# DMA transposes issued by SyncE, and for more chunks: the fourth hidden chunk of every MLP group is no longer computed turned

### What is the reference?

```python
def sq_relu_mlp(h, w1, w2):                # layers 0 and 1: w1 2048 x 8192, w2 8192 x 2048
    z = jax.nn.relu(h @ w1)
    return (z * z) @ w2

# the last layer: w_gate, w_up 2048 x 5632, w_down 5632 x 2048
h = h + (jax.nn.silu(hn @ w_gate) * (hn @ w_up)) @ w_down
```

### Which lines change?

SP issues the DMA transposes instead of ACT: after unit 6 of the next chunk it waits for `parted`, issues the transpose, and goes on with unit 7. All four hidden chunks of every MLP group go through the bytes, those of the first two swiglu groups too: 42 transposes instead of 32. `flip` is not used any more, nor are the PE turns of three chunks (those of swiglu's last group stay). DVE joins in step 3 (before: 5) and writes the lo part in step 4 (before: 6); ACT writes the hi part in step 3 (before: 6). At the start of a chunk that follows a bytes chunk PE waits for the `split_done` of the turn before.

```diff
+            def bytes_turn(self, prev):
+
+                self.eng.wait_ge(sems["parted"], self.T.add("parted"))
+                nc.sync.dma_start_transpose(turned_bytes[prev.width][:].rearrange("p a (b t) -> p (a b) t", t=P),
+                                            tmp[:].rearrange("p m n -> p (m n)").bitcast(U16)
+                                            ).then_inc(sems["bytes_turned"], 16)
...
                     self.unit(src[:, tiles, cols], width)
+                    if prev and j == 6:
+                        self.bytes_turn(prev)
                     if prep is not None:
                         self.prepare(prep, j)
...
+                return Pending("bytes", None, to, n) if apart else None
...
                         if prev and prev.kind == "bytes":
-                            if j == 2:
-                                self.bytes_turn(prev)
-                            if j == 6:
+                            if j == 3:
                                 self.bytes_hi(prev)
...
                             if j == 0:
                                 self.bytes_part()
-                            if j == 5:
+                            if j == 3:
                                 self.bytes_join(prev)
-                            if j == 6:
+                            if j == 4:
                                 self.bytes_lo(prev)
...
                 if prev and prev.kind == "bytes":
+                    self.eng.wait_ge(sems["split_done"], T.at("split_done"))
                     T.add("split_done")
...
-                if j < 3 or prep:
-                    prev = e.chunk("relu2", w, x=XT, to=ht_part(j), prev=prev, lead=first, prep=j if prep else None, n=j,
-                                   apart=j < 3)
-                else:
-                    prev = e.chunk("flip", w, x=XT, to=ht_part(j), prev=prev, n=j)
+                prev = e.chunk("relu2", w, x=XT, to=ht_part(j), prev=prev, lead=first, prep=j if prep else None, n=j,
+                               apart=True)
...
-                prev = e.chunk("up", (w_up2, 0, c), x=XT, to=ht_part(j), n=j, apart=j < hidden - 1)
+                prev = e.chunk("up", (w_up2, 0, c), x=XT, to=ht_part(j), n=j, apart=not last or j < hidden - 1)
```

More of the change, by code:

```diff
@@ L336, in build @@
         glu_z = [at("glu_z0", 192, [4, SEQ]), at("glu_z1", 196, [4, SEQ])]
-        turned_bytes = [at(f"turned_bytes{j}", 112 + 4 * j, [4 * M, 2 * P], U16) for j in range(3)]
+        turned_bytes = [at(f"turned_bytes{j}", 112 + 4 * j, [4 * M, 2 * P], U16) for j in range(4)]
         yt_h, yt_l = at("yt_h", 144, [8, SEQ], F32R), at("yt_l", 152, [8, SEQ], F32R)
@@ L526, in unit, with chunk @@
                 self.T.add("unit")
[L528 removed]
+            def bytes_turn(self, prev):
[3 more added lines that the diff above has]
+                                            ).then_inc(sems["bytes_turned"], 16)
+            def chunk(self, kind, w, units=8, width=CH, lead=None, slot=None, prep=None, order=None,
+                      prev=None, to=None, n=0, apart=False, **_):
                 src, t0, col0 = w
```

6 lines of the change are left out of this document (removed).

### What did one profiled run look like?

The page is one execution under the profiler, slowest core; times in us unless marked ns, Lnnn a source line. Parts: engine busy times, 40 slices in busy tenths (PEclk is TensorE's granted clock), DMA queues, the critical chain, the costliest instruction groups (busy, mean ns, idle before and its releaser), DMA issues.

```text
span 3134.2 us, 37778 instructions
## 1 busy us (share of the span) xinstructions
PE 3111.3 (99%) x14900; PEld 2586.4 (83%) x14900; DVE 1981.3 (63%) x2268; ACT 1561.8 (50%) x2157; POOL 277.7 (9%) x330
## 2 busy tenths in 40 slices
PE   9999999999999999999999999999999999999999
PEld 8788888888888888888888887788888888888887
DVE  6678755656555778676665656668975555555555
ACT  6666544434444669554443434563455444444344
POOL 0000000000000020011820008820000000000000
PEclk9999999999999999999999999999999999999999
DMA  7455686868677555677786967777655766676674
GB/s 244 143 160 170 188 213 184 215 200 208 195 196 220 171 182 186 215 189 207 189 214 186 217 192 219 246 237 220 200 156 174 207 204 194 198 204 195 189 213 155
DMA packets 396145, 618.43 MB, mean 197 GB/s; under 512 B 100368, under 2 KB 112064, under 8 KB 395968
## 3 DMA queue, kind: packets, MB, share of 16 engines
q1 hardware_dynamic: 324016, 592.60, 61.1%
q10 hardware_dynamic: 71952, 23.42, 6.1%
HBM read 587.09 MB, written 11.01 MB: 191 GB/s over the span
## 4 chain that ended last, share of the span: by engine, by line
PE 92%; DVE 4%; DMA 2%; ACT 1%; issue 1%; SPq 0%; ACTq 0%; DVEq 0%
PE pair L2299 28%; PE pair L2301 27%; PE pair L2300 27%; PE pair L2447 2%; PE misc_ps L2447 2%; DVE lo L1408 1%; DMA turned_bytes<-tmp 1%; PE misc_ps L2453 1%; PE pair L2453 1%; PE turn_ps L2330 1%; DMA scratch_c<-c_out 1%; PE pair L2728 0%; ACT hi L684 0%; DVE stg L1518 0%; PE misc_ps L2634 0%
## 5 line engine op out<-in xcount | busy, mean ns | idle before, releaser
L1408 DVE TENSOR_TENSOR lo<-raw,hi 128x1024 fp32r<-128x1024 f32 x1084 | 1337.1, 1245 | 727.8 <-ACT hi L684 720.0
L684 ACT ACTIVATE hi<-raw 128x1024 fp32r<-128x1024 f32 x1084 | 1133.0, 1058 | 1039.7 <-PE pair L2301 955.8
L2299 PE MATMUL pair<-hi,xt_hl 128*128 128x512 f32 (+1 forms) x2556 | 1003.7, 393 | 7.4 <-ACT stg L714 4.9
L2301 PE MATMUL pair<-lo,xt_hl 128*128 128x512 f32 (+1 forms) x2556 | 993.1, 389 | 0.0
L2300 PE MATMUL pair<-hi,xt_hl 128*128 128x512 f32 (+1 forms) x2556 | 992.4, 388 | 0.0
L2299 PE MATMUL pair<-hi,ht_h 128*128 128x512 f32 x1504 | 587.4, 391 | 2.1 <-ACT stg L714 2.1
L2300 PE MATMUL pair<-hi,ht_l 128*128 128x512 f32 x1504 | 586.0, 390 | 0.0
L2301 PE MATMUL pair<-lo,ht_h 128*128 128x512 f32 x1504 | 585.9, 390 | 0.0
L2299 PEld LDWEIGHTS pair<-hi,xt_hl 128*128 128x128 f32 x2556 | 480.5, 188 | 113.6 <-ACT stg L714 7.5
L2301 PEld LDWEIGHTS pair<-lo,xt_hl 128*128 128x128 f32 x2556 | 480.3, 188 | 100.0
L2300 PEld LDWEIGHTS pair<-hi,xt_hl 128*128 128x128 f32 x2556 | 480.7, 188 | 94.7
(11 more groups left out here) (358 smaller groups left out, 2056.8 us busy)
## 6 DMA issues: line engine op xcount, KB each, us to landing
raw<-in_mlp_w SPq DMA_DIRECT2D x512, 512.0 KB, 4.6
raw<-in_w_gate SPq DMA_DIRECT2D x88, 512.0 KB, 4.4
raw<-in_w_up SPq DMA_DIRECT2D x88, 512.0 KB, 4.4
raw<-in_w_down SPq DMA_DIRECT2D x88, 512.0 KB, 4.6
raw<-in_even_w_in SPq DMA_DIRECT2D x68, 512.0 KB, 4.3
raw<-in_odd_w_in SPq DMA_DIRECT2D x64, 512.0 KB, 4.1
raw<-in_w_in SPq DMA_DIRECT2D x64, 512.0 KB, 4.6
raw<-in_even_w_out SPq DMA_DIRECT2D x32, 512.0 KB, 4.2
```

The costliest lines, as they stand in the source:

```text
L684: nc.scalar.activation(hi[:, r], raw[:, slot], ACT.Copy).then_inc(sems["hi_ready"], 1)
L1408: nc.vector.tensor_tensor(lo[:, r], raw[:, slot], hi[:, r].bitcast(F32), ALU.subtract).then_inc(sems["lo_ready"], 1)
L2299: nc.tensor.matmul(to, xh[:, t0 + k, tok], h[:, k], start=s, stop=False)
L2301: mm = nc.tensor.matmul(to, xh[:, t0 + k, tok], l[:, k], start=False, stop=e)
```

### How fast was the old version?

| | |
|---|---|
| time, median of 3 runs | 3134.6 us |
| the profiled execution | 3135.99 us, its span 3134.2 us |
| PE busy | 3111.3 us, 99% |
| DVE, ACT, POOL busy | 63%, 50%, 9% |
| granted TensorE clock | full in every slice |
| DMA | 618.43 MB, mean 197 GB/s |
| mean of one: a unit's hi (ACT L684), its lo (DVE L1408) | 1058 ns, 1245 ns |
| mean of one: hi part (ACT L892) and lo part (DVE L1527) of a turned chunk | 1061 ns, 1248 ns |
| the chain that ended last | PE 92%, DVE 4%, DMA 2%, ACT 1%, issue 1% |

### What was expected?

PE, busy 99% of the span, was taken as the bound, plus stalls hidden by overlapping records. Terms: -22.0 + 22.1 + 1.5 = +1.6 us, 3137.6 for the profiled execution; forecast median 3136, range 3124 to 3156.

### Faster or slower?

About level: a run takes 0.34% more time than it did.

The changed kernel takes 3146.66 us (median of 6 runs, 3143.59 to 3148.04) against 3134.97 us of the kernel before on the same chip (3132.58 to 3140.98). The ratio is 1.0034, 95% interval [1.0021, 1.0047]: slower by 0.34%. The forecast was 3136 with a range of 3124 to 3156: the range held, the middle was 10.7 us too low, and the likeliest case, no difference, did not come; slower by over 0.2% had a chance of 0.34. The profiled execution of the changed kernel took 3145.65 us with a span of 3143.5, that is 9.3 more in the span than before.

A forecast was written before the change was run, and what follows sets the result against it.

The forecast's parts named there:

- The landing on SP's queue: Transposes issued by SP land in 3.9 us, upper end 7.6, without stall in 38 of the 42 chunks.
- P + 5.9: Latest free landing in nine w2 or w_down chunks, counted from P, when the chunk's bytes are parted.
- Rivals 2 and 3: 2: SP's transposes land after P + 5.9, 3145 to 3163, chance 0.32; 3: interleaving stays, over 3240, chance 0.03.
- The MLP groups: All MLP groups but layer 1's last: flips and late landings go, 9.2 us won.
- `b_raw`: Layer 1's first group: its load now stands behind a transpose, next chunk's units up to 3 us late, 1.5 taken.
- The swiglu turns: PE's turns in the first w_down chunk of two swiglu groups go, 0.9 us each, 1.8 won.
- The 11.0 us of the S5 group: Five chunks of layer 1's last group carrying S5's preparation: 125.6 instead of 114.6 us, the 11.0 booked as won.
- The stall for c_in: Layer 1's last group: c_in, behind the transpose, lands at C + 12.3 or C + 13.4; 4.7 us, four times, 18.8.
- Rival 1: c_in in layer 1's last group less late, stall 3.0 instead of 4.7 us: 3126, chance 0.27.
- unit 7 is ready near C + 23.1: S5 chunks, from chunk start C: ACT's path through scratch_c ends as delayed PE wants it; 1 us for misses.
- the 2.3 us for the first w2 chunk: Layer 1's last group: lo part needed one half unit earlier and coming 1.2 later than unit 7, 2.3 us stall.
- The sum of 22.1 us: New stalls in layer 1's last group: c_in 18.8, misses 1, first w2 chunk 2.3; bounds 6 and 37.

The follow-up runs named there:

- sp_both: Kernel before, but SP issues its 32 transposes, in three chunks of layer 1's last MLP group behind the c_in loads and stores; 3124.0 us, ratio 0.9970.
- both_first: Changed kernel, but in four chunks of layer 1's last MLP group the c_in loads and the stores go ahead of the transpose; 3113.7 us, ratio 0.9933.
- kept_busy: Changed kernel plus 17 matmuls whose result nobody reads in each of PE's four c_in waits; 3144.2 us, ratio 1.0034.
- store_first: Changed kernel, but in four chunks of layer 1's last MLP group only the stores go ahead of the transpose, c_in stays behind; 3141.7 us, ratio 1.0019.
- store_first_busy: store_first plus 17 matmuls whose result nobody reads in each of its four c_in waits; 3133.8 us, ratio 1.0000.
- act_queue: Changed kernel, but ACT issues the 42 transposes in its unit 2, as in the kernel before; 3310.7 us, ratio 1.0577.
- cin_behind: Changed kernel, but the c_in loads are issued right behind the transpose, ahead of raw unit 7; 3146.2 us, ratio 1.0037.
- cin_first: Changed kernel, but in four chunks of layer 1's last MLP group only the c_in loads go ahead of the transpose, stores stay behind; 3137.4 us, ratio 1.0010.
- sp_only: Kernel before, with only the issuer of its 32 transposes changed, to SP behind raw unit 6; 3149.5 us, ratio 1.0051.

### Why was the prediction right in part, and where it failed?

- **The landing on SP's queue.** Taken at 3.9 us, measured 3.7 in the median and 5.0 at worst, where P + 5.9 was the limit. Rivals 2 and 3 are out. Rival 2's time at P + 6, 3145, is near what was measured, but by another mechanism. The range reached that far up for rival 2's sake, so that it held is in part luck.
- **The MLP groups.** -9.2 predicted by 1862.22, and +1.5 for `b_raw`. Measured -9.6 in all, so `b_raw` cost next to nothing. Its second load landed in 7.5 us instead of 11.1, and with the early join PE waited 0.3 us around it. sp_both, with the join in unit 5, does pay there.
- **The swiglu turns.** -1.8 predicted. The lead of the kernel before falls from 11.07 to 10.18 us at the first turn (2591.27 to 2613.03) and from 10.18 to 9.24 at the second (2852.39 to 2874.14), 1.8 in all. Right. Another 0.8 us goes between the S5 group and the swiglu groups, for which the prediction had no term.
- **The 11.0 us of the S5 group.** Booked as won. both_first shows that the excess can be had in full (0.4 us remain). The traces don't put it down to slow landings: in the kernel before the three of this group landed in 3.9, 3.8 and 8.7 us, and DVE waited for none of them. ACT waited 5.2, 4.9 and 5.6 us for the store of `scratch_c`, and its hi part, the lo part and the staging before each of PE's two idles of 2.1 us came behind that:

```profile
1934.03 0.60 ACT L1219 ACTIVATE b_out<-pair 128x512 f32<-128x512 f32 x1 [4.85 <-DMA scratch_c<-c_out]
...
1943.65 0.60 ACT L714 ACTIVATE stg<-pair 128x512 f32<-128x512 f32 x1 [1.62 <-DVE ht_l L1527]
```

In both_first and sp_both, which issue the store earlier, that wait is gone in these chunks. So this is ACT's path through `scratch_c` again, and the 5.19 us row had shown it. No run moves the store alone over the kernel before, so this cause is read from traces and not tested by itself. In the changed kernel the excess can't be told apart from the new stalls.
- **The stall for c_in.** 4.7 x 4 = 18.8 predicted, 17.9 measured, at the line named. Rival 1 is out. No row shows the 1.5 us until the landing is seen in the upper of its two counts. The four waits are 4.05 to 4.91 us, inside the bounds of 4.1 to 5.2 but for 0.05.
- **The step that failed** is the sentence "unit 7 is ready near C + 23.1, just when the delayed PE wants it (C + 23.8)", with "1 us in all for misses", and with it the 2.3 us for the first w2 chunk. The sum of 22.1 us should have been 32.5. Two things went wrong there. First, ACT's path through `scratch_c` was taken as level with PE's. With PE at full clock behind the `c_in` waits it is the later one: waits of 3.4 us at unit 7's conversion and 4.4 at ht_l, against 1 and 2.3. Second, a wait was priced at its own length, and the lower clock behind it was put at nothing without a reason. After each of the five idles TensorE worked at 1.2 GHz, 21.3 us in all. If the one is cured, the other takes its place: kept_busy has 31.4 of the 32.5 us left, store_first 28.6. In store_first_busy, where both went, waits and fillings make 20.2 of the 20.5 us of excess, so there a sum of waits alone is enough. The clock's part was in the trace of the kernel before: two idles of 2.1 us before the L2299 matmuls at 1944.30 and 1971.71 have the lower clock behind them, 6.8 us at 0.50, about 3 of the 5.7 us that its waits don't explain. I had put all of it down to stalls that records hide. Windows of the kernel before, around the first:

```profile
1940.00:1944.30 4.30, 2.21 (x10) 1.50 (x8) 3.57 (x4) 1.71 (x3) 4.16 (x6) 1.00 0.99 353
1944.30:1947.00 2.70, 2.70 (x7) 2.17 (x8) 1.77 (x2) 2.70 (x4) 2.70 (x4) 0.57 0.68 214
1947.00:1950.00 3.00, 3.00 (x12) 2.36 (x12) 3.00 (x3) 0.57 (x1) 2.92 (x2) 0.82 0.57 168
```

How the missing 10.4 us divide, by kept_busy's waits: c_in +0.9 (19.7 with the fillings, against 18.8), unit 7's conversion +2.4, ht_l +2.1, 3.7 us that its waits don't explain (of which about 2.3 are the lower clock behind the ht_l idle: 4.8 us at 0.50), and 1.1 that the clock still adds in the changed kernel. That is 10.2. The division is read from one profile each, and the last two parts are worked out rather than shown by an experiment of their own.

The Trainium skill, DMA: Bandwidth & Descriptors, "Issuing engines are not separate DMA queues", says that DMAs of different issuing engines interleave, which act_queue's landings agree with. It also says that issuing on several engines only saves sequencer time, and that does not hold here: act_queue and the changed kernel differ in the issuer and its place, by 11.4 against 3.7 us of landing and 164 us of time. "Queues, rings and completion order" of the same page of the Trainium skill, by which descriptors are consumed in order within a ring and the round robin is between queues, agrees with both runs, though the pause at `parted` may have its share in the 3.7.

### What carries over to other kernels?

A DMA issue that waits for a semaphore holds up what its engine would issue next: here six DMAs stood behind one such wait (`c_in` and the stores), and PE and ACT waited 4.1 and 12.4 us for them. Before moving one there, list what is behind it with the time at which each is wanted, the stores that free a buffer too, and issue those that are ready first: with the same 42 transposes this kernel was 0.34% slower when they were issued ahead of four small loads and two stores, in four chunks, and 0.67% faster when they came behind these. When the order of a queue delays two users, price both paths to the point where they meet and take the later; curing one alone gave 9.9 or 3.9 us out of 32.1. The sign in a profile is that PE's wait moves to another line and the total stays, as in cin_behind.

### What was not expected of the hardware?

- TensorE's granted clock after an idle. All eight idles of 4.05 to 4.91 us at the S5 turn, in the changed kernel and in store_first, and the four of 3.6 to 4.4 before ht_l (changed, cin_first, cin_behind, kept_busy) have 0.50 behind them, for 3 to 7 us with the part that falls into the idle. So have the three of 4.19 to 6.05 in sp_only. Of the shorter ones some have and some have not: the two of 2.1 us in the kernel before and those of 2.44, 2.79 and 3.11 in cin_behind have, its one of 2.83 and the 2.41, 2.67 and 2.52 of cin_first have not. The length of the idle alone does not tell. The 3.52 of cin_first can't be judged, as its next idle, of 4.35 us, follows 0.33 us later and the clock falls in that.
- 4 us of matmuls that nobody reads, laid into each of four waits, kept the granted clock at 1.00 behind them. Where nothing else was late this brought 7.9 us of 3141.7, and in kept_busy, where another path was, 1.1 us of the group.
- The landing of a 512 KB transpose of 16-bit data, from one tile on the chip to another, is 3.6 to 5.0 us from the queue that issues the raw units too, in order with them (the changed kernel), and 3.8 to 15.1 from another one, beside them (act_queue).
